# Three token groups, one group's mixer and merge alternating on TensorE with another group's feed-forward, and list-scheduled ScalarE and VectorE

**Trace summary.** The page is one execution under the profiler, slowest core; times in us unless marked ns, Lnnn a source line. Parts: engine busy times, 40 slices in busy tenths (PEclk is TensorE's granted clock), DMA queues, the critical chain, the costliest instruction groups (busy, mean ns, idle before and its releaser), DMA issues.

```text
span 5298.3 us, 79976 instructions; the slowest of 8 cores (4913.4 to 5298.3 us)
## 1 busy us (share of the span) xinstructions
PE 4983.1 (94%) x28848; PEld 3010.8 (57%) x28848; DVE 2267.9 (43%) x4056; ACT 1835.4 (35%) x3222; POOL 230.4 (4%) x304
## 2 busy tenths in 40 slices
PE   6899988999899988999999999899999999999998
PEld 4566645565566654555655655555555656555554
DVE  5732375324732276312653127622147221573312
ACT  5621264213722164211642116511147121462211
POOL 0000000000000000000000000000000000000000
PEclk9999999999999998988877887787887878877787
DMA  6455433444343423333333333233342333323334
GB/s 126 56 69 76 71 50 61 62 69 72 56 72 67 77 51 57 64 64 57 62 58 57 60 58 57 51 56 56 52 71 49 62 56 60 65 43 57 56 54 105
DMA packets 179838, 334.31 MB, mean 63 GB/s; under 512 B 7296, under 2 KB 49408, under 8 KB 179456
## 3 DMA queue, kind: packets, MB, share of 16 engines
q0 software_dynamic: 165568, 308.30, 35.8%
q1 hardware_dynamic: 13888, 20.90, 1.3%
HBM read 627.07 MB, written 10.39 MB: 120 GB/s over the span
## 4 chain that ended last, share of the span: by engine, by line
PE 79%; DVE 12%; issue 3%; ACT 3%; DMA 1%; DVEq 0%; ACTq 0%; SPq 0%; POOLq 0%
PE ps L258 77%; DVE vc L282 2%; DVE xc L282 2%; PE ps L337 2%; DVE bB L525 2%; DVE bC L282 1%; DVE R L271 1%; DVE vc L275 1%; DVE xr_sb L271 1%; ACT xc L268 1%; DVE bB L282 1%; DMA wbuf<-ws 1%; DMA x_sb<-xp 1%; ACT L268 1%; ACT xr_sb L268 1%
## 5 line engine op out<-in xcount | busy, mean ns | idle before, releaser
L258 PE MATMUL ps<-u_sb,wbuf 128*128 128x344 bf16 (+1 forms) x19200 | 3305.4, 341 | 73.7 <-DVE u_sb L282 37.5
L258 PEld LDWEIGHTS ps<-u_sb,wbuf 128*128 128x128 bf16 x19200 | 2008.2, 105 | 1352.0 <-issue 104.4
L258 PE MATMUL ps<-R,wbuf 128*128 128x344 bf16 (+1 forms) x8832 | 1531.7, 340 | 58.1 <-DVE R L271 58.1
L258 PEld LDWEIGHTS ps<-R,wbuf 128*128 128x128 bf16 x8832 | 919.6, 104 | 640.0 <-issue 75.7
L271 DVE TENSOR_TENSOR x_sb<-x_sb,ps 128x344 f32<-128x344 f32 (+1 forms) x384 | 200.6, 523 | 678.7 <-PE ps L258 596.4
L268 ACT ACTIVATE sqb<-x_sb 128x344 bf16<-128x344 f32 (+1 forms) x432 | 183.3, 487 | 808.7 <-PE ps L337 716.1
L238 POOL DMA_DIRECT2D wbuf<-ws x296 | 227.2, 767 | 5017.4 <-PE ps L258 2822.7
L282 DVE SCALAR_TENSOR_TENSOR xc<-xr_sb,vec_sb,xc 128x1032 f32<-128x1032 f32 (+1 forms) x288 | 275.6, 957 | 186.0 <-ACT xc L268 161.0
L268 ACT ACTIVATE bC<-ps 128x344 f32<-128x344 f32 x336 | 156.7, 466 | 480.8 <-PE ps L258 480.7
L268 ACT ACTIVATE bA<-ps 128x344 f32<-128x344 f32 (+1 forms) x222 | 103.1, 464 | 612.1 <-PE ps L258 344.1
L268 ACT ACT_TABLE_LOAD x225 | 288.7, 1283 | 70.4 <-PE ps L258 39.0
(11 more groups left out here) (61 smaller groups left out, 1909.9 us busy)
## 6 DMA issues: line engine op xcount, KB each, us to landing
wbuf<-ws POOLq DMA_DIRECT2D x168, 1024.0 KB, 7.9
wbuf<-ws POOLq DMA_DIRECT2D x64, 1280.0 KB, 9.4
wbuf<-ws POOLq DMA_DIRECT2D x64, 704.0 KB, 6.4
y<-x_sb SPq DMA_DIRECT2D x10, 688.0 KB, 5.2
x_sb<-xp SPq DMA_DIRECT2D x2, 2064.0 KB, 13.8
x_sb<-xp SPq DMA_DIRECT2D x2, 1376.0 KB, 12.4
gw<-ws POOLq DMA_DIRECT2D x4, 512.0 KB, 12.0
sto<-st_out SPq DMA_DIRECT2D x4, 408.0 KB, 2.6
```

The lines of the kernel that those rows point to most:

```text
L258: last = e.matmul(out=bank[:, 0:n], lhsT=lt, rhs=rh, start=(i == 0), stop=(i == len(pairs) - 1))
```

**Timings so far.**

| | us |
|---|---|
| median of 3 runs (lowest, highest) | 4935.62 (4932.81, 5339.96) |
| profiled execution: span of its slowest core | 5298.3 |
| profiled execution: spans of cores 0 to 3 | 4913.4 to 4930.3 |
| core 2: TensorE busy with matmuls | 4528.0 |
| core 2: VectorE busy, ScalarE busy | 2268.6, 1833.5 |
| core 2: TensorE waiting for VectorE at the gate matmuls (line 482) | 176.5 |

**Reference program.**

```python
for l in range(DEPTH):                       # 4 layers, D_MODEL 1024, D_FF 2816
    u = rmsnorm(x, norm1_g[l])
    xr, gr, bc, cc, hc, ga, gb = jnp.split(u @ w_in[l], offs, axis=-1)
    xr, new_rc = causal_dwconv(xr, rconv_st[l], rnn_conv_w[l], rnn_conv_b[l])   # width 4
    hseq, h_last = rglru(xr, h_st[l], ...)   # two block-diagonal gates, then a scan along the tokens
    ya = hseq * jax.nn.gelu(gr)
    vc, new_sc = causal_dwconv(cc * hc, sconv_st[l], sc_conv_w[l])              # width 3
    yb = bc * vc
    m = sigmoid(ga) * (ya @ w_branch_a[l]) + sigmoid(gb) * (yb @ w_branch_b[l])
    x = x + m @ w_out[l]
    v = rmsnorm(x, norm2_g[l])
    x = x + (silu(v @ w_ff_gate[l]) * (v @ w_ff_up[l])) @ w_ff_down[l]
return rmsnorm(x, final_norm_g), states
```

**Change tried.** There are three token groups of 712, 708 and 708 columns with two tiles each. Step k is one layer of one group, layer by layer, and TensorE's list alternates pieces of `mix` (mixer, merge, output projection) of step k with pieces of `ffn` of step k-1, by the share of matmuls done (`run`). Weights come one chunk matrix (1024 columns) at a time through a ring of 8 buffers, the gates through two. Activations and VectorE work are put in order by a list scheduler in the program (`order`), with assumed costs; TensorE, GpSimd and SyncE keep the program's order. Inside a mixer chunk the matrices come in the order xr, cc, hc, bc, gr. SiLU and the sigmoids are made from tanh and one VectorE operation; the constants 0.5 that this leaves are taken up by the steps that add to x.

```diff
-TPG = TP // 2
-TW = 344
 GROUPS = [
-    dict(off=0, n=TPG, tiles=[(0, TW), (TW, TW), (2 * TW, TW)], samp=False),
-    dict(off=TPG, n=TPG + TS, tiles=[(0, TW), (TW, TW), (2 * TW, TW + TS)], samp=True),
+    dict(off=0, P=712, S=0, tiles=[(0, 356), (356, 356)]),
+    dict(off=712, P=708, S=0, tiles=[(0, 354), (354, 354)]),
+    dict(off=1420, P=TP - 1420, S=TS, tiles=[(0, 354), (354, 354)]),
 ]
...
-WBUF = 5120
+NRING = 8
+NT = 6
+NSB = 3
 NSQ = 3
...
+    def order(self):
+        fixed = {"pe": [], "pool": [], "sp": []}
...
+            for e in ENGS:
+                if e in fixed:
+                    if head[e] >= len(fixed[e]):
+                        continue
+                    cand = [fixed[e][head[e]]]
+                    if cand[0].left:
+                        continue
+                else:
+                    cand = open_[e]
+                pick = None
+                for o in cand:
+                    at = placeable(o)
+                    if at is None:
+                        continue
+                    start = max(free[e], o.ready, at)
+                    rank = o.prio
+                    if e == "act" and o.aset is not None and table not in o.aset:
+                        rank += 60
+                    k = (start, rank)
+                    if pick is None or k < pick[0]:
+                        pick = (k, o, start)
+                if pick is not None and (best is None or pick[2] < best[1]):
+                    best = (pick[1], pick[2], e)
...
+            free[e] = start + o.cost
+            if o.inc == 16:
+                wire = max(wire, start + 900) + o.lat
+                o.end = wire + 1500
+            else:
+                o.end = start + o.cost + o.lat
+            lists[e].append(o)
...
+    p_bank = Pool(8, alone=True)
+    p_ring = Pool(NRING)
+    p_gring = Pool(2)
+    p_t = Pool(NT)
+    p_s = Pool(NSB)
+    p_sq = Pool(NSQ)
...
+    def load_w(l, off, n):
+        w = Tile(p_ring, ring)
+        src = ws_d[l, :, off:off + n]
+        b = w.b
+        def fn(e):
+            return e.dma_start(out=ring[b.slot][:, 0:n], in_=src, max_dma_last_dim=4096)
+        o = S.op("pool", fn, [], w.d, cost=800, lat=n * 128 * 4 / 300.0, key="ring")
+        return w, o
...
+    def mix(l, g, nxt):
...
+            gb = new_t()
+            for t in range(2):
+                o, n = tiles[t]
+                bank = proj(w, um_sb, d_um, t, G)
+                act(gb.ap(o, n), bank.ap(0, n), AF.Gelu_apprx_tanh, bank.d, [gb.d[t]], n, aset=("gelu",))
+            yield 16
...
+            stt(iv.ap(0, W), iv.ap(0, W), 1.0, xc.ap(0, W), ALU.add, ALU.mult, xc.d, iv.d, W)
+            act(tv.ap(0, W), av.ap(0, W), AF.Tanh, av.d + [d_der], tv.d, W, bias=DER(3, l, c), scale=DER(3, l, c),
+                aset=T_TANH, ptrs=2)
+            act(av.ap(0, W), av.ap(0, W), AF.Exp, [d_der], av.d, W, bias=DER(2, l, c), scale=DER(2, l, c), aset=("exp",),
+                ptrs=2)
+            act(tv.ap(0, W), tv.ap(0, W), AF.Sqrt, [], tv.d, W, scale=0.25, aset=("sqrt",))
+            stt(tv.ap(0, W), av.ap(0, W), 1.0, tv.ap(0, W), ALU.add, ALU.mult, av.d, tv.d, W)
+            stt(iv.ap(0, W), tv.ap(0, W), 0.5e-6, iv.ap(0, W), ALU.max, ALU.mult, tv.d, iv.d, W)
...
+            sig = []
+            for j in range(2):
+                w, _ = load_w(l, off + j * 1024, 1024)
+                s = new_t()
+                for t in range(2):
+                    o, n = tiles[t]
+                    bank = proj(w, um_sb, d_um, t, G)
+                    act(s.ap(o, n), bank.ap(0, n), AF.Tanh, bank.d, [s.d[t]], n, scale=0.5, aset=T_TANH)
+                sig.append(s)
+                yield 16
...
+        nb = [Tile(p_bank, ps) for _ in range(2)]
+        for oc in range(NCH):
+            w, _ = load_w(l, O_OUT + oc * W_OUT, 1024)
+            for t in range(2):
+                o, n = tiles[t]
+                go = G["off"] + o
+                bank = proj(w, R, d_R, t, G, k0=16)
+                stt(K(x_sb[:, oc, go:go + n]), bank.ap(0, n), 0.5, K(x_sb[:, oc, go:go + n]), ALU.mult, ALU.add,
+                    bank.d, [d_x[g][oc][t]], n)
...
+    def ffn(l, g, final):
+        G = GROUPS[g]
+        tiles = G["tiles"]
+        for j in range(NFF):
+            off = O_FF + j * W_FF
+            w, _ = load_w(l, off, 1024)
+            s = []
+            for t in range(2):
+                n = tiles[t][1]
+                bank = proj(w, uf_sb, d_uf, t, G)
+                q = Tile(p_s, sbt)
+                SILU(q, bank, n)
+                s.append(q)
+            yield 16
+            w, _ = load_w(l, off + 1024, 1024)
+            for t in range(2):
+                o, n = tiles[t]
+                bank = proj(w, uf_sb, d_uf, t, G)
+                tt(K(H[:, j, o:o + n]), bank.ap(0, n), s[t].ap(0, n), ALU.mult, bank.d + s[t].d, [d_H[j][t]], n)
+            yield 16
+        for oc in range(NCH):
+            off = O_DN + oc * W_DN
+            ws = [load_w(l, off + q * 1024, min(1024, W_DN - q * 1024))[0] for q in range(3)]
+            for t in range(2):
+                o, n = tiles[t]
+                go = G["off"] + o
+                bank = mm([(ws[k // 8], (k % 8) * 128, K(H[:, k, o:o + n])) for k in range(NFF)], n,
+                          [d_H[k][t] for k in range(NFF)])
+                stt(K(x_sb[:, oc, go:go + n]), bank.ap(0, n), DSC, K(x_sb[:, oc, go:go + n]), ALU.mult, ALU.add,
+                    bank.d, [d_x[g][oc][t]], n)
+                yield 22
...
+    def SILU(q, bank, n):
+        act(q.ap(0, n), bank.ap(0, n), AF.Tanh, bank.d, q.d, n, scale=0.5, aset=T_TANH)
+        stt(q.ap(0, n), q.ap(0, n), 1.0, bank.ap(0, n), ALU.add, ALU.mult, bank.d, q.d, n)
+    DSC = 0.5
...
+    def run(a, b):
+        ta, tb_ = MIXN, FFNN
+        da = db = 0.0
+        A = B = True
+        while A or B:
+            share = min(1.0, max(0.0, (da / ta - LAG) / (HEAD - LAG)))
+            if A and (not B or db / tb_ >= share):
+                v = next(a, None)
+                if v is None:
+                    A = False
+                    da = ta * 10
+                else:
+                    da += v
+            else:
+                v = next(b, None)
+                if v is None:
+                    B = False
+                else:
+                    db += v
+    MIXN = 8 * 84 + 8 * 64 + 8 * 18
+    FFNN = NFF * 32 + 8 * 44
+    LAG, HEAD = CFG
...
+    for k in range(len(seq) + 1):
+        a = mix(*seq[k], after(k)) if k < len(seq) else none()
+        b = ffn(*seq[k - 1], k == len(seq)) if k > 0 else none()
...
+        run(a, b)
...
+CFG = (0.05, 0.96)
```

More of the change, by code:

```diff
@@ L58 @@
[L58 to L76, removed]
+    __slots__ = ("w", "r", "buf", "alone")
@@ new lines, in __init__, with new @@
+    def __init__(self, buf=None, alone=False):
+        self.w = None
+        self.r = []
+        self.buf = buf
+        self.alone = alone
+class Buf:
+    __slots__ = ("pool", "seq", "slot", "ops", "d")
+    def __init__(self, pool, parts):
+        self.pool = pool
+        self.seq = None
+        self.slot = None
+        self.ops = []
+        self.d = [Dep(self, pool.alone) for _ in range(parts)]
+class Pool:
+    def __init__(self, n, alone=False):
+        self.n = n
+        self.alone = alone
+        self.made = 0
+        self.placed = 0
+        self.holder = [None] * n
+    def new(self, parts=1):
+        return Buf(self, parts)
@@ new lines, with op @@
+class Op:
+    __slots__ = ("i", "eng", "fn", "cost", "lat", "preds", "alloc", "aset", "key", "inc", "end", "left", "succ",
+                 "ready", "val", "prio", "soft")
+class Sched:
+    def __init__(self):
+        self.ops = []
+    def op(self, eng, fn, reads=(), writes=(), cost=100, lat=0, aset=None, key=None, prio=0):
+        o = Op()
+        o.i = len(self.ops)
+        o.eng, o.fn, o.cost, o.lat, o.aset = eng, fn, cost, lat, aset
+        o.key = key or eng
+        o.inc = 16 if key else 1
+        o.preds = set()
+        o.soft = set()
+        o.alloc = []
+        o.end = None
+        o.prio = o.i + prio
+        for t in list(reads) + list(writes):
+            b = t.buf
+            if b is not None and (not b.ops or b.ops[-1] is not o):
+                if not b.ops:
+                    o.alloc.append(b)
+                    b.seq = b.pool.made
+                    b.pool.made += 1
+                else:
+                    o.soft.add(b.ops[0])
+                b.ops.append(o)
@@ L78, in _waits @@
         for t in reads:
             if t.w is not None:
-                need(*t.w)
+                o.preds.add(t.w)
+            if t.alone:
+                o.preds.update(t.r)
         for t in writes:
             if t.w is not None:
[L83 to L91, removed]
+                o.preds.add(t.w)
@@ L92, in _mark @@
+            o.preds.update(t.r)
         for t in reads:
-            t.r[k] = v
+            t.r.append(o)
         for t in writes:
[L95 to L110, removed]
+            t.w = o
```

(265 more changed lines are left out.)

683 lines of the change are left out of this document (265 added, 418 removed).

**Forecast.** TensorE was taken to bound the kernel: about 4,300 us of dense matmuls, plus 50 for the start, 60 first mixer, 80 handovers and waits, 20 last norm and store, gave about 4,510 us, range 4,390 to 4,700.

**Outcome.** The edit saved 7.7% of the run time.

The changed kernel took 4551.67 us in the median of 4 runs, against 4934.22 us before: a ratio of 0.9226, 95% interval 0.9208 to 0.9244, so 7.7% faster. In one of the four executions of either kernel the cores of one die show a lower granted clock and take longer (with the change 0.92 and up to 4,867 us); comparisons here leave such executions or, where said, such cores out.

What follows compares the result with a forecast made beforehand.

Steps and rivals of the forecast that it cites:

- the mixer's holes: TensorE's lost time, some 630 us of core 2's 4,930, most in the mixer; feed-forward matmuls would fill it.
- Dense rate: All matmuls on TensorE: some 28,848 at a mean of 149 ns, about 4,300 us.
- The rest beside it: Time of the whole kernel beyond the 4,300 us of matmuls: 210 us.
- The start: Beginning of the kernel, time beside the matmuls: about 50 us.
- the first mixer: First mixer, running alone, time beside the matmuls: 60 us.
- the end: Last norm and store, time beside the matmuls: 20 us.
- Handovers and waits: Between steps, and from an order made with assumed costs: 12 times 5 to 8 us, say 80.
- room: VectorE and ScalarE, busy 2,269 and 1,834 us before the change, could take more work beside TensorE.
- two-step SiLU: SiLU in two steps adds some 300 us to VectorE, still well below TensorE's time.
- The weights' third pass: Weight traffic rises from 308 to some 462 MB, its queue from 37% to about 60%; TensorE should not notice.
- The rival: Unbroken matmuls bring both dies to clock 0.873 on every run: about 5,140 us; slower by over 2% has chance 0.06.

**Why the prediction was right.**

The forecast was 4,510 us; the kernel took 4,552.

The main cause of the gain: TensorE's list puts matmuls of another group's feed-forward where it stood idle in the mixer, and ScalarE and VectorE get an order in which they can serve both streams. With the alternation alone taken out the kernel took 5,185 us, with the list scheduler alone taken out (ScalarE and VectorE in plain program order) 5,246 or more, against 4,552 with both and 4,934 before. The order need not come from a scheduler: with the mixer's gate and scan chain put into the next chunk by hand, as the kernel before has it, and one conversion to bf16 put later, the alternation alone took 4,720 us, 214 less than before; the list scheduler brought the last 168.

That TensorE bounds the kernel and that the mixer's holes were the loss: right. TensorE's idle time fell by 239 us and its busy time by 140, the second in keeping with a mean granted clock of 0.993 instead of 0.967: after a hole of some 4 us in the old mixer 9 matmuls were done in 2 us instead of 15.

Dense rate, forecast as 149 ns and 4,300 us: measured 149.8 ns, 4,321 us.

The rest beside it, forecast as 210 us: 230. The start was forecast as 50 and measured as 50, the first mixer as 60 and 45 (cut at 80 and 320 us), the end as 20 and 19. Handovers and waits were forecast as 80 and measured as 115: this term was mis-sized. The largest single one that was looked at is the last handover, which lost 20 us in 80; what makes up the others is not worked out. The misses partly cancel: 21 us of the rate and 35 of this term, less 16 of the first mixer and the end, are the miss of some 40. That the sum came so close is to that extent luck.

Handovers and waits from an order made with assumed costs were forecast as 5 to 8 us a step; 115 us in twelve steps are 9.6. The prediction also took for granted what the order brings. It counted busy time of VectorE and ScalarE against TensorE's and found room. In plain program order the two are busy for about as much (2574 and 1921 us, against 2475 and 1878) and the kernel is 6% slower than before (5,246 us): room is not enough, the order of their lists decides. In one stretch of that run VectorE first waited 4.42 us for ScalarE and then worked for 10 us at the mixer's chain and convolution, and TensorE stood 6.19 us for a feed-forward product that came behind them. Whether the waits or the long unbroken work weigh more, no run shows.

VectorE's extra work for two-step SiLU, forecast as some 300 us, was sized right (528 operations of 0.52 us, 273 us) and without effect: with SiLU as one activation the kernel took 4,541 us. The weights' third pass was forecast to take their queue to 60% and to go unnoticed by TensorE; it took the queue to 71.8% and cost TensorE 7.6 us of waiting.

The rival, a clock of 0.873 on every core and run by unbroken matmuls, did not come about: all eight cores show 0.993 or 0.994 in the profiled execution.

**What to carry to other kernels.**

Where one engine bounds a kernel and stands idle in one stage only, work of an independent group can fill the holes; count the idle time and, for TensorE, the half-clock matmuls behind each hole. Then look at the engines that serve both streams: not only their busy time but the order of their lists, since an operation that waits for another engine, or a long run of work, holds up everything behind it, and the wait of one engine passes on to the other. Put long chains a stage later than they are made, by hand or by a list scheduler; here, counted from plain program order, the first brought three quarters and the second the rest.

**What the runs showed of the hardware.**

Weights in pieces of 64 to 256 KB, nearly all 256, instead of 512 to 1,280 KB: the queue's share rose from 37.1% to 71.8% for 1.51 times the bytes (308.30 to 465.69 MB), which is 3,268 us of the span against 1,829, 1.79 times, so a byte cost some 18% more DMA time. That the size of the pieces does it is not shown by itself; with the same pieces spread over 5,183 us, the alternation taken out, the queue's time was much the same (63.0%, 3,266 us). A table load costs ScalarE 1.28 us and, where it was looked at, nothing visible beside: with the list scheduler taken out, an activation ended at 864.58 us, the load ran from 864.60 to 865.88, and the next activation began at 865.89.
